# DMA transposes for every block from the first queries on, and an opening reordered around first weights in two halves

### Which function is being tuned?

```python
# x (8, 2048, 2048) f32; one layer
h = _rmsnorm(x, norm_g[l])
proj = h @ w_in[l]                       # 2048 x 5656 weights
(qa, kca, vca, ksa, vsa, kwa, vwa, za, ga, qb, kb, vb, zb) = jnp.split(proj, offsets, axis=-1)
qa = _rope(...)                          # 8 heads of 128
kc = _compress(_rope(kca), ...); vc = _compress(vca, ...)
o_cmp, p_cmp = _compressed_attention(qa, kc, vc)
sel_idx = _select_blocks(p_cmp, S)
o_sel = _selected_attention(qa, _rope(ksa), vsa, sel_idx)
o_win = _banded_attention(qa, _rope(kwa), vwa, WIN_A)        # window 512
y_a = (g0 * o_cmp + g1 * o_sel + g2 * o_win) * jax.nn.silu(za)
o_b = _banded_attention(_rope(qb), _rope(kb), vb, WIN_B, sink=sinks)   # 16 heads of 64, window 128
y_b = o_b * jax.nn.silu(zb)
x = x + jnp.concatenate([y_a, y_b], axis=-1) @ w_out[l]
return _rmsnorm(x, final_g)
```

### Which lines change?

Only `KC_KS_KW` and `VC_VS_VW` are still turned by TensorE and copied by ScalarE. Every other block is turned by one DMA transpose from its `KR` buffer to its place in SBUF, issued by SP once VectorE has filled the buffer; one for block j waits until that for block j-2 has landed. Consumers, and writers that reuse a `KR` buffer, wait for the DMA's semaphores. Merged stages no longer split a block's matmuls at 12, and the two first output blocks are no longer put between the last turns.

In the opening the halves of the first weight group have semaphores of their own. The third tile of x is asked for when the second has landed, and the second weight half after the third tile has landed. The first two blocks run matmuls 0 to 8 on the first half and 8 to 16 later, and the preparation of the next tiles is moved among them.

```diff
+EARLY = (KC_KS_KW, VC_VS_VW)
+N_EARLY = 2 * NT
...
+def wait_turned(e, p, b):
+
+    for j in range(max(0, b.j - N_EARLY - 1), b.j - N_EARLY + 1):
+        e.wait_ge(p.d_kt[j % 2], 16 * (j // 2 + 1))
+
+
+def wait_kr_free(e, p, b):
+
+    if b.j >= NKR + N_EARLY:
+        wait_turned(e, p, BY_J[b.j - NKR])
+    elif b.j >= NKR:
+        e.wait_ge(p.pe_kt, b.j - NKR + 1)
...
+    def turned(b):
+
+        ts_ = slice(b.tt * 128, (b.tt + 1) * 128)
+        j = b.j - N_EARLY
+        if b.bid == K1_V1:
+            dst = p.KA[1][:, :, ts_]
+        elif b.bid == KB_VB:
+            dst = p.KB[:, :, ts_]
+        elif b.bid in (QA0, ZA0):
+            dst = p.QYA[:, 0:4, ts_]
+        elif b.bid in (QA1, ZA1):
+            dst = p.QYA[:, 4:8, ts_]
+        else:
+            dst = p.QB[0 if b.bid in (QB0, ZB0) else 1][:, :, ts_]
+        e.wait_ge(p.dve_kr, b.kd)
+        if j >= 2:
+            e.wait_ge(p.d_kt[j % 2], 16 * (j // 2))
+        e.dma_start(out=dst, in_=p.KR[b.j % NKR][:, 0:128 * CHUNKS[b.bid]], transpose=True).then_inc(p.d_kt[j % 2], 16)
...
     e.wait_ge(p.d_x[1], 16)
+    e.dma_start(out=p.XIN[2], in_=xv[2]).then_inc(p.d_x[2], 16)
     rope_table(0)
-
-    e.wait_ge(p.d_w[R0], 32)
-    e.dma_start(out=p.XIN[2], in_=xv[2]).then_inc(p.d_x[2], 16)
-    for r in range(1, NRT):
-        rope_table(r)
...
             t = it[1] + 3
+            if t == 3:
+                e.wait_ge(p.d_x[2], 16)
+            elif t == 4:
+
+                e.wait_ge(p.d_w[R0], 16)
...
+            if nm == "w0":
+                dst = space(bid)
+                e.dma_start(out=dst[:, 0:8, :], in_=p.wb_d[bid][:, 0:8, :]).then_inc(p.d_w0a, 16)
+
+                e.wait_ge(p.d_x[2], 16)
+                e.dma_start(out=dst[:, 8:16, :], in_=p.wb_d[bid][:, 8:16, :]).then_inc(p.d_w[R0], 16)
...
-    o.add("xs", 0)
-    o.add("xm", 0)
-    o.add("prep", 0)
-    o.add("xs", 1)
-    o.add("xm", 1)
-    o.add("prep", 1)
-    o.add("xs", 2)
-    for t in range(NT):
-        if t + 2 < NT:
+
+    for t in range(3):
+        o.add("xs", t)
+        o.add("xm", t)
+        if t < 2:
+            o.add("prep", t)
+    first = [o.block(KC_KS_KW, t, BANKS[t]) for t in range(2)]
+    for b in first:
+        o.add("mm", b, 0, 8)
+    o.add("prep", 2)
+    o.add("xs", 3)
+    o.add("xm", 3)
+    o.add("mm", first[0], 8, 16)
+    o.add("prep", 3)
+    o.add("xs", 4)
+    o.add("mm", first[1], 8, 16)
+    o.held = first
+    o.rot = 2
+    for t in range(2, NT):
+        if t + 2 < NT and t != 5:
...
-        elif kind == "kt":
+        elif kind == "kt" and it[1].bid in EARLY:
             turn(it[1])
...
-            e.wait_ge(p.act_kt, blk_of((QA0, QA1)[u.k], 4 * u.Q + 3).j + 1)
+            wait_turned(e, p, blk_of((QA0, QA1)[u.k], 4 * u.Q + 3))
...
-            e.wait_ge(p.act_kt, NKT - 2)
-        if tt == NT - 2 and blk == 3:
-            e.wait_ge(p.act_kt, NKT)
+            wait_turned(e, p, blk_of(ZA1, NT - 1))
+        if blk == 3:
+            wait_turned(e, p, blk_of(ZB1, tt))
```

More of the change, by code:

```diff
@@ L120 @@
 LB = 2
-TURN_AT = 12
+EARLY = (KC_KS_KW, VC_VS_VW)
+N_EARLY = 2 * NT
 class Blk:
@@ L154, in add, with block @@
         self.items.append(item)
-    def block(self, bid, tt, bank, own=False):
+    def block(self, bid, tt, bank):
         c = self.c
         b = Blk()
-        b.bid, b.tt, b.bank, b.w, b.own = bid, tt, bank, WIDTH[bid], own
+        b.bid, b.tt, b.bank, b.w = bid, tt, bank, WIDTH[bid]
         b.prev = self.bank_of.get(bank)
-        b.kt0 = max(b.prev.j + 1 if b.prev is not None and b.prev.own else 0, self.turned_in.get(bank, 0))
+        b.kt0 = self.turned_in.get(bank, 0)
         b.nbt0 = self.nbt_in.get(bank, 0)
@@ L181, in block @@
         b.rd, b.ra, b.kd, b.ka = c["rd"], c["ra"], c["kd"], c["ka"]
[L183 to L186, removed]
+        if bid in EARLY:
+            b.tbank = 4 if b.j % 2 else 7
+            b.tfree = max(0, b.j - 1)
             self.turned_in[b.tbank] = c["j"]
@@ L195, in dense @@
         self.add("mm", b, 0, 16)
-        if bid != GATES:
+        if bid in EARLY:
             self.held.append(b)
[L198 to L202, removed]
+        elif bid != GATES:
             self.add("kt", b)
-        self.held = []
+        if self.held and (bid not in EARLY or len(self.held) > 2):
+            self.add("kt", self.held.pop(0))
 Q_SEL = {2: 0, 3: 1}
@@ L321, in merge @@
     cur = None
-    done = None
     f0 = steps[0].f
@@ L327, in merge @@
     search, bias, found = None, None, None
[L329 to L333, removed]
     def left_out(u):
@@ L338, in left_out @@
         o.n_nbt += 1
-        last = o.bank_of.get(free)
-        turned = max(last.j + 1 if last is not None and last.own else 0, o.turned_in.get(free, 0))
-        o.add("nbt", u, free, turned)
+        o.add("nbt", u, free, o.bank_of[free])
         o.nbt_in[free] = o.n_nbt
     def piece(n):
-        nonlocal cur, done, bank, search, bias
+        nonlocal cur, bank, search, bias
         while n > 0 and (cur is not None or seg["todo"]):
@@ L350, in piece @@
                 bid, tt = seg["todo"].pop(0)
-                cur = [o.block(bid, tt, bank, True), 0]
+                cur = [o.block(bid, tt, bank), 0]
             b, k0 = cur
-            k1 = min(16 if k0 >= TURN_AT else TURN_AT, k0 + n)
+            k1 = min(16, k0 + n)
             o.add("mm", b, k0, k1)
@@ L357, in piece @@
             cur[1] = k1
-            if k1 == TURN_AT:
-                turn()
             if k1 == 16:
                 seg["done"] += 1
-                cur, done, bank = None, b, 9 - bank
+                cur, bank = None, 9 - bank
+                o.add("kt", b)
                 if search is not None:
@@ L383, in merge @@
             if i == 0:
[L385 to L388, removed]
+                piece(16)
                 o.add(head, [o.bank_of[0], o.bank_of[1]])
@@ L413, in merge @@
         flush()
-    o.held.append(done)
     o.rot = 1
@@ L448, in plan_order @@
             o.add("xs", t + 3)
-        if t == 5:
-            for tt in range(6):
+        if t == 4:
+            for tt in range(5):
                 o.dense(VC_VS_VW, tt)
-        elif t > 5:
+                if tt == 1:
+                    o.add("prep", 6)
+                    o.add("xm", 7)
+        elif t > 4:
             o.dense(VC_VS_VW, t)
@@ L456, in plan_order @@
             o.add("load", "ga")
-        if t + 2 < NT:
+        if t + 2 < NT and t != 4:
             o.add("prep", t + 2)
@@ L491, in plan_order @@
             o.add("load", "wo%d" % (t // 4 - 1))
-    for m, b in enumerate(o.held):
-        o.add("out", m)
-        o.add("kt", b)
     return o
@@ L501 @@
 NB = len(BLOCKS)
-NKT = sum(1 for _it in ORDER.items if _it[0] == "kt")
+BY_J = {b.j: b for b in BLOCKS if b.bid != GATES}
+def wait_turned(e, p, b):
[6 more added lines that the diff above has]
+        e.wait_ge(p.pe_kt, b.j - NKR + 1)
 def blk_of(bid, tt):
@@ L645, in alloc @@
     p.d_w = {R0: sem("d_wr0"), R1: sem("d_wr1"), QAW: sem("d_wqa")}
-    p.d_ga, p.d_w2 = sem("d_ga"), sem("d_w2")
+    p.d_kt = [sem("d_kt0"), sem("d_kt1")]
+    p.d_ga, p.d_w2, p.d_w0a = sem("d_ga"), sem("d_w2"), sem("d_w0a")
     p.d_wo = [sem(f"d_wo{i}") for i in range(3)]
@@ L701, in sync_program @@
                 e.dma_start(out=p.XIN[t % 3], in_=xv[t]).then_inc(p.d_x[t % 3], 16)
+            if t == 4:
+                for r in range(1, NRT):
+                    rope_table(r)
             if t == 9:
@@ L710, in sync_program @@
             b = it[1]
+            if b.bid not in EARLY:
+                turned(b)
             if b.bid in ROPED and b.r + NRT < len(roped):
@@ L798, in load @@
                 e.wait_ge(p.pe_pm, blk_of(before, NT - 1).n + 1)
-            slab(space(bid), p.wb_d[bid], p.d_w[SPACE[bid]])
+            if nm == "w0":
[3 more added lines that the diff above has]
+                e.dma_start(out=dst[:, 8:16, :], in_=p.wb_d[bid][:, 8:16, :]).then_inc(p.d_w[R0], 16)
+            else:
+                slab(space(bid), p.wb_d[bid], p.d_w[SPACE[bid]])
     m = 0
@@ L856, in w_of @@
     w = WIDTH[bid]
-    return (p.SPACE[SPACE[bid]][:, 0:16 * w].rearrange("p (k c) -> p k c", k=16), p.d_w[SPACE[bid]], 32 * LANDED[bid])
+    return (p.SPACE[SPACE[bid]][:, 0:16 * w].rearrange("p (k c) -> p k c", k=16), p.d_w[SPACE[bid]],
+            32 * LANDED[bid] - (16 if SPACE[bid] == R0 else 0))
 def pe_program(p):
@@ L876, in matmuls @@
         if k0 == 0:
-            if b.tt == 0:
+            if b.tt == 0 and b.bid == KC_KS_KW:
+                e.wait_ge(p.d_w0a, 16)
+            elif b.tt == 0:
                 e.wait_ge(landed, count)
             e.wait_ge(p.dve_ht, 2 * b.tt + 2)
-            if b.prev is not None and not b.prev.own:
+            if b.prev is not None:
                 e.wait_ge(p.dve_pm, b.prev.rd)
@@ L886, in matmuls @@
                 e.wait_ge(p.act_selb, b.nbt0)
+        if k0 == 8 and b.tt == 0 and b.bid == KC_KS_KW:
+            e.wait_ge(landed, count)
```

(23 more changed lines are left out.)

### What did one profiled run look like?

The page is one execution under the profiler, slowest core; times in us unless marked ns, Lnnn a source line. Parts: engine busy times, 40 slices in busy tenths (PEclk is TensorE's granted clock), DMA queues, the critical chain, the costliest instruction groups (busy, mean ns, idle before and its releaser), DMA issues.

```text
span 1318.5 us, 28774 instructions; the slowest of 8 cores (1310.2 to 1318.5 us)
## 1 busy us (share of the span) xinstructions
PE 1231.7 (93%) x8691; PEld 676.6 (51%) x8854; DVE 620.7 (47%) x1607; ACT 601.7 (46%) x1110; POOL 233.2 (18%) x562
## 2 busy tenths in 40 slices
PE   2699999989999999898999999999999999999997
PEld 1345556545656556565655544555544444444443
DVE  1435534375654545665352355766633332433334
ACT  3657521256666666676676413546622222112111
POOL 0001000033322212432121102646500010000000
PEclk9889999999999999999999999999999999999999
DMA  7948162800020002101200213003040694443432
GB/s 161 218 139 208 48 114 55 159 14 18 17 49 14 14 9 55 26 14 29 50 2 1 47 36 76 12 3 66 2 128 1 107 149 160 156 164 128 162 127 96
DMA packets 38015, 99.96 MB, mean 76 GB/s; under 512 B 12528, under 2 KB 27248, under 8 KB 28144
## 3 DMA queue, kind: packets, MB, share of 16 engines
q0 software_dynamic: 10992, 36.93, 16.1%
q1 hardware_dynamic: 26880, 61.19, 13.7%
HBM read 118.26 MB, written 16.78 MB: 102 GB/s over the span
## 4 chain that ended last, share of the span: by engine, by line
PE 85%; DVE 6%; DMA 4%; issue 3%; ACT 1%; DVEq 0%; SPq 0%; POOL 0%; ACTq 0%; POOLq 0%
PE bk L888 28%; PE pvt L1040 17%; PE sc L888 17%; PE pvt L974 7%; PE sc L948 6%; PE sc L951 3%; PE bk L898 3%; DMA KV<-x 3%; DMA R<-w_big 1%; PE pvt L913 1%; PE pvt L1018 1%; DVE U L1341 1%; PE pvt L870 1%; DVE ta L1246 1%; DVE QYA L1341 1%
## 5 line engine op out<-in xcount | busy, mean ns | idle before, releaser
L888 PE MATMUL bk<-R,HT 128*128 128x512 bf16 (+1 forms) x1881 | 500.0, 366 | 16.8 <-DMA R<-w_big 6.1
L1182 ACT ACTIVATE px<-sc 128x512 bf16<-128x512 f32 (+4 forms) x576 | 284.6, 500 | 158.8 <-PE sc L951 69.9
L888 PEld LDWEIGHTS bk<-R,HT 128*128 128x128 bf16 x1952 | 179.7, 98 | 160.2 <-issue 28.6
L888 PE MATMUL sc<-R,HT 128*128 128x512 bf16 x841 | 194.6, 382 | 1.4 <-issue 0.2
L974 PE MATMUL pvt<-KV,px 128*128 128x129 bf16 x1648 | 182.9, 221 | 6.8 <-DVE U L1321 3.8
L974 PEld LDWEIGHTS pvt<-KV,px 128*128 128x128 bf16 x1648 | 130.2, 98 | 95.9 <-issue 16.0
L948 PE MATMUL sc<-QYA,KV 128*128 128x512 bf16 (+3 forms) x512 | 166.1, 325 | 3.3 <-ACT px L1182 2.6
L888 PEld LDWEIGHTS sc<-R,HT 128*128 128x128 bf16 x864 | 83.2, 99 | 91.9 <-issue 3.5
L845 POOL TENSOR_SCALAR_AFFINE_SELECT px<-px 128x128 bf16<-128x128 bf16 x256 | 77.9, 307 | 232.3 <-ACT px L1182 228.6
L1246 DVE TENSOR_TENSOR ta<-bk,rt 128x512 f32<-128x512 f32 (+2 forms) x80 | 44.6, 558 | 115.0 <-PE bk L888 106.5
L1040 PE MATMUL pvt<-HT,QYA 128*128 128x512 bf16 x377 | 90.0, 379 | 0.4
(11 more groups left out here) (161 smaller groups left out, 1438.7 us busy)
## 6 DMA issues: line engine op xcount, KB each, us to landing
R<-w_big POOLq DMA_DIRECT2D x20, 1024.0 KB, 13.2
KV<-x SPq DMA_DIRECT2D x19, 1024.0 KB, 6.9
R<-x SPq DMA_DIRECT2D x8, 1024.0 KB, 4.8
out<-KV SPq DMA_DIRECT2D x8, 1024.0 KB, 3.9
out<-R SPq DMA_DIRECT2D x7, 1024.0 KB, 3.8
rt<-ropeA SPq DMA_DIRECT2D x64, 96.0 KB, 2.6
HT<-w_out POOLq DMA_DIRECT2D x6, 1024.0 KB, 12.3
QYA<-x SPq DMA_DIRECT2D x5, 1024.0 KB, 7.0
```

The lines of the kernel that those rows point to most:

```text
L888: i = e.matmul(p.BK[b.bank][:, 0:b.w], lhsT=p.HT[:, kc, b.tt * 128:(b.tt + 1) * 128], rhs=w_[:, kc, :], start=(kc == 0), stop=(kc == 15))
L1182: e.activation(out=p.PX[s.f % NPX][0:rows, s.lo:s.hi], in_=p.BK[s.f % 2][0:rows, s.lo:s.hi], func=ACTF.Exp, scale=1.0 / math.sqrt(128.0)). ...
```

### How long did it take before?

| | |
|---|---|
| median of 3 runs | 1320.69 us |
| profiled execution: time, span of its slowest core | 1319.9 us, 1318.5 us |
| spans of the 8 cores | 1310.2 to 1318.5 us |
| granted TensorE clock, mean of the slowest core | 0.992 |
| busy: PE, PEld, DVE, ACT, POOL | 93%, 51%, 47%, 46%, 18% |
| chain that ended last, by engine | PE 85%, DVE 6%, DMA 4%, issue 3%, ACT 1% |
| PE busy, 0 to 40 us | 9.00 of 40.00 us |
| DMA share, 0 to 40 us, 1040 to 1160 us | 0.81, 0.63 |

### What did the forecast say?

TensorE was taken to bound the kernel, busy 93% of the span. The terms 28 + 4 + 9 - 5 = 36 us gave 1285 us, with 1262 to 1316 us as the range.

### What happened to the run time?

About level: a run takes 0.47% less time than it did.

The changed kernel takes 1316.51 us (median of 7 runs, 1310.64 to 1355.85) beside 1320.69 us; the ratio to the kernel before is 0.9953, with a 95% interval of 0.9942 to 0.9964. That is 6.2 us (0.47% of 1320.69). The longest runs are from a disturbed state of the chip and are left out of the ratio. The forecast was 1285 us, with 1262 to 1316 us as its range.

A forecast was written before the change was run, and what follows sets the result against it.

The forecast's parts named there:

- The work taken off TensorE: Turns of 144 blocks leave TensorE, 128 blocks' worth at 0.22 us each: 28 us gained.
- The charge for stalls: Dense stages and hand-overs: transposes of 4 to 6 us, more beside weight loads, cost 5 us in stalls.
- The strongest case on the other side: 9 us per transpose holds 64 dense blocks to 4.5 us each: 53 us lost, 1350 us; chance of slower 0.20.
- The opening: Half the weights first and an earlier third tile give back parts of two TensorE waits: 9 us gained.
- the DMA share of 0.81: In the opening, the forecast's reason why more than 9 us is unlikely, since the bytes stay.
- ScalarE's copies: Merged stages, where TensorE waits now and then for ScalarE: removing its copies gains 4 us.

### Why was the prediction wrong?

**The main cause.** The transposes free TensorE as forecast, but a transpose issued while a weight load is in flight mostly lands only once that load has landed (up to 25.6 us from its issue, against 2.5 us alone), and the change puts such transfers on the path. Without the later weight loads the changed kernel takes 0.9801 of the time of before, 26.3 us less; with them 0.9953, 6.2 us less. So some 20 us are given back behind loads. The loads alone are no cost: without them the kernel that turns its blocks on TensorE takes 0.9995 of its time.

**How a transpose waits.** It takes turns with the load, packet for packet: in 3 us of the changed kernel 76 packets of 256 B of a transpose went beside 76 of 8 KB of a load. A transpose of four 128x128 chunks has 512 such packets and a load of two 1 MB halves 288 in all, so the load is mostly through first, however small the transpose is in bytes. The Trainium skill ("DMA: Bandwidth & Descriptors", Queues, rings and completion order) says that each DMA engine takes turns between queues packet by packet. The trace agrees with its 76 and 76.

**The work taken off TensorE: right.** The forecast put 28 us on it, from 0.22 us per block and 128 blocks' worth; by the code it is 160 blocks, 144 blocks' worth, or 32 us. On one core of the kernel before the turns that left take 33.2 us, from each one's start to the next matmul's. A dense block's period went from 3.67 to 3.45 us, and the dense stage ahead of the second attention from 62.7 to 58.9 us.

**The charge for stalls: mis-sized, and this is the step that failed.** A transpose was to take 4 to 6 us, more beside weight loads, and 5 us were charged for stalls in the dense stages and at the hand-overs. Stalls behind loads cost some 20 us, as above. A transpose takes 2.5 us by the median and up to 25.6 us beside a load. The strongest case on the other side had 9 us for every transpose; 8 to 12 us is what the last dense stage saw, with three groups of output weights loaded back to back. The price appeared at the consumers: the first attention starts late, since VectorE waits for one of four buffers that a transpose still holds (2.3 to 8.0 us of TensorE's time by core, 1.8 before, and up to 12.4 us with the output weights of the last dense stage left out); the second attention stops 3.1 to 3.9 us in its middle for queries; and the output waits 1.8 to 5.6 us for x that stood behind the late transposes in SP's queue. With three output weight loads left out, the last went and the kernel was 6.2 us faster; with the first x asked for sooner it went too, for 3 us.

**What a hole costs besides itself.** The granted clock was at the lower of its levels, 1.2 GHz, for 41.7 us per core by the mean, 20.4 us before; on one core it was 0.54 in the 7 us behind the output's wait. At half speed that is at most 10.7 us more, (41.7 - 20.4) / 2. Of the 21.3 us, 6.4 lie in the opening, before 175 us, and 14.9 behind it; of these 10.8 go without the later weight loads.

**The opening: wrong in sign.** 9 us were forecast for an earlier first matmul and third tile. With the opening alone the kernel took 1321.40 us beside 1318.71 us of the kernel before on the same chip, 2.5 us more (ratio 1.0019). The first matmul did come 5 us sooner, but TensorE, on the slowest core, then waited 6.4 us for the second half of the first weights and 8.3 us for the second group. That group's last half landed at 66.7 us in the changed kernel and at 64.8 us in the kernel before, by the mean of the cores: the bytes were there later, not sooner. The forecast had named the DMA share of 0.81 and not drawn that conclusion. Put back to the old opening, the changed kernel gained some 6.5 us; why that is more than 2.5 us is not settled.

**ScalarE's copies: nothing shown.** 4 us were put on them in the merged stages. In the first attention 11.3 us of turns left TensorE on one core, and the stage is 2.6 us shorter by the mean, 3.8 us without loads; part of its waits moved, such as those for the block search, from 1.7 to 4.2 us. What holds that stage was not tried.

**The sum, by the mean of the cores.** Behind the opening 1155.8 us became 1126.8 without later loads, 29.0 us less; the loads give back 14.4 (1141.2), the opening 2.6. The slowest core decides, and there it is more: two of the four cores whose opening ran late also had the longer first attention, up to 1146.9 us behind the opening.

**What stays open.** Why the old opening gives the changed kernel back 6.5 us when the new one costs the kernel before 2.5, and what holds the first attention. More turning buffers, loads moved between transposes, or loads in smaller packets were not tried.

### What carries over to other kernels?

Before work is moved from an engine to DMA, look up what the same queue's small transfers take while large loads are in flight, not their median: here 2.5 us alone and up to 25.6 us beside 1 MB halves of weights. Count its packets too, not only its bytes: each goes in turn with one of the load. A transfer that somebody waits for within a few us needs buffers for a whole load's duration, or a place in time where no load runs, and whatever stands behind it in an in-order queue inherits its delay. An opening that is bound by bytes is not shortened by starting the first matmul sooner.

### What was unexpected of the hardware?

Beside a load, a packet of a small transfer takes its turn with one of the load, whatever its size: a transpose of 128 KB has 512 of 256 B and lands mostly behind the load, while in the kernel before three 96 KB tables, 144 packets each, landed in 8.8 to 11.7 us beside loads, two of them 0.4 and 2.1 us before the load did. Thirteen transposes in a row with two in flight took 2.4 us each without loads, so transposes hardly disturb each other.
